# A 1-core three-block transformer kernel: the half slot's split queued ahead of the other work between two pieces of weights

**Trace summary.** The page is one execution under the profiler, slowest core; times in us unless marked ns, Lnnn a source line. Parts: engine busy times, 40 slices in busy tenths (PEclk is TensorE's granted clock), DMA queues, the critical chain, the costliest instruction groups (busy, mean ns, idle before and its releaser), DMA issues.

```text
span 1226.0 us, 18008 instructions
## 1 busy us (share of the span) xinstructions
PE 1185.9 (97%) x7066; PEld 977.5 (80%) x7066; DVE 865.5 (71%) x1506; ACT 705.8 (58%) x1179; POOL 180.3 (15%) x250
## 2 busy tenths in 40 slices
PE   7999999999999999998899999999989999999998
PEld 5887778777888888875688888888867787888887
DVE  6588747875797778785578887877776377655654
ACT  6555565565765566576476565676763345654542
POOL 2073306350000000251110000011024000000000
PEclk9999999999999999999999999999999999999999
DMA  7743435432464554643337544463343133565551
GB/s 275 270 172 122 154 108 202 138 104 69 172 212 174 198 206 172 216 138 103 104 104 292 203 177 173 174 225 138 104 138 105 69 137 138 207 205 177 188 185 69
DMA packets 28579, 199.76 MB, mean 163 GB/s; under 512 B 3200, under 2 KB 3216, under 8 KB 5200
## 3 DMA queue, kind: packets, MB, share of 16 engines
q1 hardware_dynamic: 27504, 194.03, 45.1%
q0 software_dynamic: 848, 4.29, 0.9%
q10 hardware_dynamic: 144, 0.30, 0.1%
HBM read 195.99 MB, written 2.62 MB: 162 GB/s over the span
## 4 chain that ended last, share of the span: by engine, by line
PE 87%; DVE 5%; ACT 4%; issue 2%; POOL 1%; DMA 1%; POOLq 0%; SPq 0%; DVEq 0%; ACTq 0%
PE ps L2109 27%; PE ps L2142 20%; PE ps L2271 17%; PE ps L2275 9%; PE ps L2127 2%; PE ps L2216 2%; PE ps L2200 1%; PE ps L2175 1%; DVE wl L1640 1%; PE ps L2353 1%; PE ps L2162 1%; ACT wh L1371 1%; PE ps L2190 1%; POOL small L1216 1%; ACT arena L1427 1%
## 5 line engine op out<-in xcount | busy, mean ns | idle before, releaser
L1640 DVE TENSOR_TENSOR wl<-raw,wh 128x1024 fp32r<-128x1024 f32 (+1 forms) x366 | 437.6, 1224 | 48.1 <-ACT wh L1371 48.1
L1371 ACT ACTIVATE wh<-raw 128x1024 fp32r<-128x1024 f32 (+1 forms) x366 | 373.3, 1049 | 104.9 <-PE ps L2109 62.4
L2109 PE MATMUL ps<-wh,XX 128*128 128x512 f32 (+1 forms) x1056 | 282.0, 400 | 1.4 <-ACT XX L1387 0.8
L2271 PE MATMUL ps<-XX,wh 128*128 128x512 f32 x960 | 239.9, 392 | 0.0
L2109 PEld LDWEIGHTS ps<-wh,XX 128*128 128x128 f32 x1056 | 188.6, 189 | 41.2 <-issue 4.9
L2271 PEld LDWEIGHTS ps<-XX,wh 128*128 128x128 f32 x960 | 174.1, 189 | 32.1
L1216 POOL TENSOR_TENSOR small<-small,keep 128x8 f32<-128x8 f32 (+3 forms) x52 | 76.9, 1487 | 767.5 <-DVE small L1653 446.0
L2109 PE MATMUL ps<-wl,XX 128*128 128x512 f32 (+1 forms) x528 | 141.5, 390 | 1.7 <-DVE wl L1640 1.6
L2275 PEld LDWEIGHTS ps<-XX,wl 128*128 128x128 f32 x960 | 130.7, 190 | 11.3 <-DVE wl L1640 2.1
L2275 PE MATMUL ps<-XX,wl 128*128 128x256 f32 x960 | 134.2, 283 | 1.2 <-DVE wl L1640 1.2
L2142 PE MATMUL ps<-wh,HH 128*128 128x512 f32 x392 | 124.4, 399 | 0.3 <-ACT HH L1443 0.3
(11 more groups left out here) (231 smaller groups left out, 1192.4 us busy)
## 6 DMA issues: line engine op xcount, KB each, us to landing
raw<-in_w SPq DMA_DIRECT2D x181, 1024.0 KB, 4.9
scr<-arena POOLq DMA_DIRECT2D x1, 1536.0 KB, 9.2
raw<-in_w SPq DMA_DIRECT2D x2, 528.0 KB, 3.9
x<-in_xr SPq DMA_DIRECT2D x2, 512.0 KB, 6.1
x<-in_x SPq DMA_DIRECT2D x2, 512.0 KB, 8.1
arena<-scr POOLq DMA_DIRECT2D x1, 1024.0 KB, 10.3
out<-x SPq DMA_DIRECT2D x4, 256.0 KB, 2.0
arena<-in_c POOLq DMA_DIRECT2D x1, 716.0 KB, 4.4
```

Of the source, the lines that this page charges most:

```text
L1371: s.activation(K.wh[n % RING][:, o], K.raw[n % RAW][:, o], ACT.Copy).then_inc(S["hi"], 1)
L1640: v.tensor_tensor(K.wl[n % RING][:, o], K.raw[n % RAW][:, o], K.wh[n % RING][:, o].bitcast(F32), ALU.subtract).then_inc(S["lo"], 1)
L2109: e = pe.matmul(o, xa[:, 4 * si + j, t], wt[:, j, :], start=i == 0 and si == 0, stop=i == 11 and si == 1, skip_group_check=True)
L2271: e = pe.matmul(K.bank[b], h[:, k, cols], K.XX[:, k], start=k == 0, stop=False, skip_group_check=True)
```

**Starting point.**

- median of 3 runs: 1231.02 us (1228.06 to 1231.5)
- the profiled execution's own time: 1227.92 us
- its span: 1226.0 us
- granted TensorE clock: 0.999
- PE busy: 1185.9 us (97%)
- DVE busy: 865.5 us (71%)
- ACT busy: 705.8 us (58%)
- weights read: 194.03 MB in queue 1, 45.1% of the DMA engines' span

**Computes.**

```python
def first_block(x, ...):
    for i in range(DEPTH):                      # DEPTH = 2
        hn = rmsnorm(x, attn_norm[i])
        if i % 2 == 0:
            x = x + mixer_dilated(hn, a_w_qkv[j], ...)   # w_qkv: 1024 x 9216
        else:
            x = x + mixer_moba(hn, b_w_qkv[j], ...)      # w_qkv: 1024 x 3072
        hn = rmsnorm(x, ffn_norm[i])
        x = x + conv_ffn(hn, ...)               # up 1024 x 5632, down 2816 x 1024
    return x

def second_block(x, ...):
    h = rms_norm(x, attn_norm[l])
    proj = h @ w_in[l]
    y_dn = gated_deltanet_branch(...)
    y_swa = sliding_window_branch(...)
    merged = gates[:, :, 0] * (y_dn @ w_branch_dn[l]) + gates[:, :, 1] * (y_swa @ w_branch_swa[l])
    x = x + merged @ w_out[l]
    h2 = rms_norm(x, ffn_norm[l])
    return x + (jax.nn.silu(h2 @ w_gate[l]) * (h2 @ w_up[l])) @ w_down[l]
```

**Patch.** In `pump` the step taken from `late` is added to the order ahead of the attention's step and the other chains' steps, and no longer behind them. The number of steps in each `pump` and the work in each step stay as they were. Since an engine issues its instructions in order, ScalarE's copy and VectorE's subtraction of a half slot now stand ahead of what the other steps of the same `pump` give that engine. TensorE, GpSimd and the DMA queues have no part in the splitting steps.

```diff
     def pump(self, prepare=True):
+        if self.late and prepare:
+            self.hurry()
         while self.loq:
             try:
                 next(self.loq[0])
...
             except StopIteration:
                 self.hiq.remove(g)
-        if self.late and prepare:
-            self.hurry()
```

**Predicted.** The prediction took TensorE to bound the kernel: +8 to +12 us for late transposes, less 2 to 3 us of weight waits and what spare lag absorbs, net about +5 on 1231, so 1236 us, range 1224 to 1254.

**Effect.** Slower: a run takes 1.6% more time than it did.

The changed kernel takes 1250.07 us (median of 4 runs, 1247.63 to 1250.26), against 1231.07 us before (4 runs). The ratio is 1.0155, with a 95% interval of 1.0129 to 1.018: slower by 19 us. The profiled execution spans 1248.2 us where the one before spans 1226.0.

What follows compares the result with a forecast made beforehand.

Steps and rivals of the forecast that it cites:

- The direction: Whole kernel: slower by over 0.3% had chance 0.47, within 0.3% had 0.31, faster by over 0.3% had 0.22.
- the earlier split: TensorE's waits for weights, 3.4 us in all, are what the change can remove; 2 to 3 us were subtracted.
- the attention's and heads' steps: On ScalarE and VectorE, every attention, head or row step now stands behind 1.0 to 1.2 us of splitting.
- the granted clock of 0.999: TensorE, busy 1185.9 of 1226.0 us at this clock; the change can act only on its 40 us of idling.
- the late transposes of the probabilities: TensorE's transposes, counted as 24 late: a third to a half grow by about 1 us, +8 to +12 us.
- The first copy of a slot: ScalarE: it waits until TensorE finishes the piece just queued, 104.9 us idle before these copies, now holding back ready attention work.
- The way to the other side: Earlier release, 48.1 us of ScalarE and VectorE mutual waiting out of the way, late transposes gaining: near 1224 us.

**Why the kernel became slower, and what the prediction had of it.**

The main cause: ScalarE's copy of the second half of each slot, 1049 ns long, moved in front of copies that TensorE was about to need, most of all the copy that takes the transposed heads out of PSUM. TensorE waits 4.3 us longer for that one (4.0 us at the heads' transposes, where it didn't wait for it before, and 0.3 us at the scores) and 3.5 us longer for the scaled probabilities and their transposed copy. With this one copy queued ahead and all others left as they were, the kernel takes 1248.31 us, 1.014 times the time before (1.0108 to 1.0172); with the whole change it takes 1250.07 us, 1.0155 times (1.0129 to 1.018). In the profiled executions the loss has two halves. TensorE idles longer (51.0 us in place of 40.1), and the same 7066 matmuls run for 1197.2 us in place of 1185.9, since the mean granted clock falls from 0.999 to 0.989. Over more executions the kernel before has a median clock of 0.996, so between the medians about 0.007 x 1240 = 9 us of clock are missing (an estimate), and filling the gaps gave back 7 of the 19 us: the clock's part is somewhat smaller than half. What makes each fall come where it does isn't shown; that filling gaps takes falls away is.

Point by point:

- The direction was right, and so were two of its grounds: that the earlier split can save at most the 3.4 us of waits for weights, and that the attention's and heads' steps would pay. Waits for weights shrank by 1.2 us, where 2 to 3 us were forecast; all of the loss lies in the three mixers (7.7, 8.4 and 6.3 us of 22.2 in the profiled executions), none in the FFNs.
- The size was wrong: +5 us was forecast and +19 measured, inside the range given (1224 to 1254) but near its upper end. That it lies inside is owed to the width of the range, and so in part to luck: with what its own terms measured, 3.5 us for the transposes and the copy after them less 1.2 us for the weights, the sum comes to +2.3 us.
- The first mis-sized term is the clock. The prediction took the granted clock of 0.999 as given and said that only the idle time can change. The busy time changed as much: +11.3 us. With 23 throwaway products in six of the gaps of the changed kernel the clock went from 0.989 to 0.995, and the time from 1250.07 to 1243.0 us, although the waits stayed.
- The second is the late transposes of the probabilities. They were counted as 24, 9 by the matmul and 15 by the weight load ahead of it, but the 9 are among the 15: each such stall shows once in either list, as the two lines under this list do for one. With 15, a third to a half of them growing by 1 us is 5 to 7.5 us. The prediction had 8 to 12 us; the matmuls' waits for them and for the copy after them grew by 2.1 and 1.4 us. What grew in their place is a wait that was not in the sum: the heads' transposes for ScalarE's copy of the turned heads, 5 waits and 4.0 us where there were none, and single waits in the delta rule, of which one of 2.5 us is new and another of 2.5 us is gone. Four further waits grew by about 1 us each.
- One mechanism was wrong. The prediction made much of the first copy of a slot, which waits until TensorE has finished with the part of the ring that it writes, and would hold back ready work. ScalarE's idle time there did rise, from 104.9 to 159.7 us. But with only this first copy queued ahead it rises as far, to 162.6 us, and the kernel takes 1.0019 times the time before (1.0 to 1.0037). With only the second copy ahead it stays at 106.3 us, and the whole loss is there. Idle time of ScalarE, which isn't the bottleneck, was no measure of harm.
- The way to the other side, a time near 1224 us, counted on VectorE getting its 48.1 us of waiting for ScalarE's copies out of the way. That idle time rose instead, to 87.3 us.
- VectorE's subtractions queued ahead alone cost 8 us (1.0077, 1.0051 to 1.0103). Beside ScalarE's copies they add little: both copies ahead without the subtractions take 1.0123 times the time before. Why the parts don't add up is open.

One late transpose in the kernel before (start, us, engine, line, and in brackets the idle time before it), as the weight load and as the matmul:

```profile
852.23 0.31 PEld L2200 LDWEIGHTS ps<-keep,arena 128*128 128x128 f32 x3 [1.99 <-DVE arena L1736]
852.23 0.55 PE L2200 MATMUL ps<-keep,arena 128*128 128x128 f32 x3 [1.78 <-DVE arena L1736]
```

Of the clock's price the page "TensorE: Matmul & The Clock Gate" of the Trainium skill says, in its section "Terms", that the penalty is about the throttled time times the share of pulses that is held back. The trace agrees: 20 score matmuls that took 1.09 us before took 1.86 us in a stretch with a mean clock of 0.62, and the missing clock, about 12 us more than before in the profiled executions, is close to the 11.3 us by which TensorE's busy time grew.

**What to carry to other kernels.**

In a schedule with one order per engine, a step may be moved ahead only if nothing behind it is about to be needed by the bottleneck engine; weigh the waits on both sides in the bottleneck's own list (here 3.4 us for weights, over 13 us for the attention), not the idle time of the helpers. When TensorE is busy for 97% of the span, price a new gap twice: once as idle time, and once as the slower clock that may follow it. To find where an order costs, take the step apart: here one of its parts, moved alone, gave the whole loss (18 of 19 us), and another, with as much added idle time on ScalarE as the whole change, next to none.

**What the runs showed of the hardware that was not expected.**

- The mean granted clock isn't a fixed property of a kernel. The kernel before, with nothing changed, took 1228.07 us at a mean clock of 0.999 and 1235.67 us at 0.991. These are 7.6 us, where the missing clock differs by 0.008 x 1230 = 10 us. Which waits went with it isn't shown, as only one of its executions has a trace. So a difference of a few us in TensorE's busy time between two single profiles need not come from the change.
- The sum of TensorE's idle time doesn't settle the clock. With only the first copy ahead it is 40.1 us in the profiled execution, as before, yet the mean clock is 0.993 in place of 0.999. What does settle it isn't shown.
- A gap of 2.25 us ahead of the scores left the clock at its upper level (2.4 GHz, 1.00 in the stretch), and one of 2.81 us at the same place was followed by the lower one (0.62 in the stretch). With only the second copy ahead the gap there was 3.2 us and the lower level followed too (0.76 from 266 to 273 us). Each of these is one execution.
- Throwaway matmuls have to be sized by what the trace shows for one. 45 products were 20.4 us and gave back nothing (1249.33 us); 23 products were 11.0 us and gave back 7 us.
